# A third slab of weights interleaved with the first two, in a bank of its own

## The chip, the cores and the metric

The kernel runs on the 8 cores of one Trainium2 chip. Each core has a TensorE (matmuls), a VectorE, a ScalarE, a GpSimd and a SyncE that issues the transfers. The time is that of the slowest core, in microseconds (us) of the device; 300.87 us is the median of three runs of the kernel before (300.72 to 302.04).

## The reference

One inference step of a two-layer decoder: 2048 prompt tokens (256 of them on each core, with 144 earlier ones) and 8 x 8 sample tokens share one set of weights. The first layer mixes by window sums (pooling), the second by sliding-window attention with sinks; beside the mixer each layer has a cross-attention into 256 memory tokens. Cut to the part around the change:

```python
def rms_norm(x, g):                        # over the 1024 features
    return x * rsqrt(mean(x * x) + EPS) * g

z = rms_norm(x, norm_a) @ w_in_a           # 1024 -> 768 + 768 + 256 + 256
u, gp, qm, gm = split(z)                   # pool branch, its gate, memory query, its gate
yp = pool_mixer(u) * silu(gp)
ym = memory_branch(rms_norm(qm), gm, mem_k, mem_v)
x = x + concat(yp, ym) @ w_out_a
...                                        # second layer: the same with attention
```

The memory's keys and values are themselves `rms_norm(mem) @ w_mem_kv`.

## The kernel before, in words

Features lie on the 128 partitions, tokens along the free axis: 408 columns in the first layer (392 without the pool's own lead-in). The weights come as 58 **slabs** of 1024 x 128 (512 KB), eight blocks of 128 x 128 each, in the order of their names in `STEPS`: aq0 and aq1 are the memory queries of layer A, au0 to au5 its pool branch, am0 and am1 and ag0 to ag5 gates, m00 to m13 the memory's keys and values. Precision comes from splitting each float into a high and a low part: ScalarE writes the high part of a slab (`high`, `half_high`), VectorE the rest (`rest`, `half_rest`), and TensorE makes three passes over each block (`project`): 24 matmuls a slab. The tokens x and the memory tokens are split in the same way (`token_high` and `token_rest`; `memory_high` and `memory_rest`, which are the steps XM).

The row norm of x is applied late: the projection runs on the raw x times its gain, and the factor comes in when the sums are read. So the factors have a chain of their own. ScalarE squares x in four pieces (`token_squares`, two at the start and the steps SQ 2 and SQ 3), VectorE adds the squares (`half_sums`, `token_sums`), TensorE sums over the partitions (SX x, L601), VectorE makes variances of it (`variances`, L1111 to L1115), GpSimd takes the power -1/2 (L1435), and TensorE spreads the factors over all partitions (RB rx, `rstd_rows`, L609).

The order of the work is written out by hand. `STEPS` is a table of steps, and **each engine walks through it in order and does its own share of each step**; an engine whose next instruction waits does nothing behind it. A step `P name` is the projection of a slab on TensorE and its reading on ScalarE or VectorE. Preparing slabs runs ahead of it: at `P name`, ScalarE and VectorE note the slab three places further on (`coming`, AHEAD = 3), and split that slab when they come to the next step P. The lines of the table around the change:

```python
KW 28 | P aq0 | P aq1 | SQ 2 | SQ 3 | XM 0 | XM 1
P au0 | XM 2 | XM 3
P am0 | SX x
P m00 | RB rx | HS aq0 | EV au0 | EV am0
```

The first two slabs are handled apart. They come in two halves (four blocks each), their halves and the quarters of x alternate on SP's queue, and TensorE alternates between them, two blocks at a time (`PAIR`). Before the walk through the table ScalarE and VectorE run a fixed list: the halves of slabs 0 and 1, the quarters of x, slab 2 whole, the first two squares. SP issues the transfers in order; a slab's place among the four raw buffers comes free when the slab four places before it has been split, so slab 4 (m00) waits for slab 0.

The sums of most slabs go to the two banks of `ps_z` in turn (ring `Z`): the third user of a bank waits until the first has been read. The au and am0 sums are read only at the steps EV, behind RB rx. A further bank, `ps_h`, takes the row transposes (`head_rows`, steps HN) and, at the very end, slab bo2 (ring `Z2`).

Of the kernel before, what the change touches and what calls it, by code (L numbers as in the profile page):

```python
# [22 lines left out]
ALU = mybir.AluOpType  # L23
# [4 lines left out]
P = 128  # L28
D = 1024
KC = D // P  # L30
# [29 lines left out]
MB = [0, P]  # L60
PAIR, LATER = ("aq0", "aq1"), ("au0", "am0")
RAW_SLOTS, SPLIT_SLOTS, AHEAD, HEAD_SLOTS = 4, 3, 3, 3
# [43 lines left out]
STEPS = """  # L106
KW 28 | P aq0 | P aq1 | SQ 2 | SQ 3 | XM 0 | XM 1
P au0 | XM 2 | XM 3
P am0 | SX x
P m00 | RB rx | HS aq0 | EV au0 | EV am0  # L110
# [118 lines left out]
def build(nc, io):  # L229
    with ExitStack() as ctx:  # L230
# [6 lines left out]
        def sems(name, n):  # L237
            return [sem(f"{name}{i}") for i in range(n)]
# [77 lines left out]

        Z = Ring(sems("z_full", 2), sems("z_free", 2), [n for n in steps("P") if n not in MEM + [BO[2]]])
        Z2 = Ring(sems("z2_full", 1), sems("z2_free", 1), [BO[2]])

        def sums_of(name):  # L320

            ring = Z2 if name == BO[2] else Z
            return ring, ps_h if ring is Z2 else ps_z[:, Z.bank(name)]
# [12 lines left out]
            sem(n) for n in ("mem_done", "key_squares", "key_sums", "key_rstd", "keys_in", "values_in"))  # L336
        gains_in, first_in, first_high, first_low = sem("gains_in"), sems("first_in", 4), sem("first_high"), sem("first_low")
        consts_in = sem("consts_in")
# [23 lines left out]
        def loads(s):  # L362

            return s // RAW_SLOTS + (s % RAW_SLOTS > 1)

# [87 lines left out]
        def _(sp):  # L453
# [16 lines left out]
            def load_half(s, h):  # L470
                dma(raw[:, s, HALVES[h]], io["w"][s, :, HALVES[h]]).then_inc(first_in[2 * h + s], 16)

            load_half(0, 0)
            load_x(0)
            load_half(1, 0)
            load_x(1)
            load_half(0, 1)
            load_half(1, 1)
            load_x(2)
            load_x(3)  # L480
            load_slab(2)
            dma(tables[:, gains:early], io["tables"][:, gains:early]).then_inc(early_in, 16)
# [43 lines left out]
        def _(pe):  # L526
# [45 lines left out]
            def project(name, part=slice(0, KC)):  # L572
# [3 lines left out]
                if part.start == 0:  # L576
                    ring.wait_free(pe, name)
                    if ring is Z2:
                        H.wait_read(pe, NORMED[-1])
                    if name in PAIR:  # L580
                        pe.wait_ge(first_low, s + 1)
                    else:
                        pe.wait_ge(low_in, s + 1)
                order = [6, 7, *MIXED] if name in AO else [6, 7, 0, 1, 2, 3, 4, 5] if name in BO else list(range(KC))
                for i, kc in list(enumerate(order))[part]:
                    if name in FIRSTS:
                        wait_moving(name, kc)
                    if name in PAIR and kc == HALVES[1].start:
                        pe.wait_ge(low_in, s + 1)
# [185 lines left out]
            for kind, name in STEPS:  # L775
# [6 lines left out]
                elif kind == "PA":  # L782
                    project(name, slice(0, PART))
                elif kind == "P" and name == PAIR[0]:
                    for q in range(KC // 2):
                        for twin in PAIR:
                            project(twin, slice(2 * q, 2 * q + 2))
                elif kind == "P" and name not in PAIR:
                    project(name, slice(PART if ("PA", name) in STEPS else 0, KC))
# [29 lines left out]
        def _(act):  # L819
# [153 lines left out]
            def half_high(s, h):  # L973

                act.wait_ge(first_in[2 * h + s], 16)
                f(slabs[:, s, 0, HALVES[h]], raw[:, s, HALVES[h]], ACT.Copy).then_inc(high_in if h else first_high, 1)
# [3 lines left out]
            half_high(1, 0)  # L980
            token_high(1)
            half_high(0, 1)
            half_high(1, 1)
            token_high(2)
            token_high(3)
            high(2)
            token_squares(0)
            token_squares(1)
            coming = len(SLABS)
            for kind, name in STEPS:  # L990
# [4 lines left out]
                if kind == "P":  # L995
                    coming = SLAB[name] + AHEAD
                    if name == AQ[0]:
# [54 lines left out]
        def _(dve):  # L1052
# [75 lines left out]
            def pool_inputs(name):  # L1128
                c = AU.index(name)
                b = Z.wait_full(dve, name)  # L1130
                r = token_factors(name)
                ve.tensor_tensor(u[:, c, 0:UPROMPT], ps_z[:, b, 0:UPROMPT], r[:, 0:UPROMPT], ALU.mult)
                ve.tensor_tensor(u[:, c, USAMPLE:UW], ps_z[:, b, UPROMPT:NX], r[:, UPROMPT:NX], ALU.mult).then_inc(Z.free[b], 1)

# [196 lines left out]
            half_rest(1, 0)  # L1331
            token_rest(1)
            half_rest(0, 1)
            half_rest(1, 1)
            token_rest(2)
            token_rest(3)
            rest(2)
            half_sums(0)
# [91 lines left out]
        def _(pool):  # L1430
# [43 lines left out]
            def window_sums(c):  # L1474

                Z.wait_read(pool, AU[c])
                if c == 0:
# [192 lines left out]
```

## Time and profile before

| | |
|---|---|
| median of three runs | 300.87 us |
| profiled execution, its own time | 301.3 us |
| its span on the slowest core (core 2) | 299.5 us |
| spans of the eight cores | 296.5 to 299.5 us |
| busy: TensorE, VectorE, ScalarE, GpSimd | 97%, 65%, 50%, 32% |
| chain of waits: TensorE, VectorE, DMA, GpSimd, ScalarE | 76%, 9%, 4%, 3%, 3% |
| moved by DMA | 41.41 MB, 138 GB/s in the mean |

All times inside a profile are in us from the start of the core's span, on core 2 where no other is named. A row of a timeline has the start, the duration, the engine, the line of the kernel, the operation, what it writes and reads, and how many instructions of the kind were merged; in brackets the idle time of the engine before it, and what ended that. A wait for several things is put down to the last.

### The profile page before, as it was taken

What the parts mean: (1) busy time and instruction counts of PE and PEld (TensorE: products, weight loads), DVE (VectorE), ACT (ScalarE), POOL (GpSimd) and SP (SyncE); (2) the same over time, 40 slices, a digit from 0 to 9 for tenths busy, and PEclk for the clock granted to TensorE, in tenths of its full rate; (3) what the DMA queues carried; (4) which work ended last, traced back from release to release, by engine and by line L of the source; (5) the groups of instructions that cost most, each with busy time, mean ns of one, the idle gap of its engine ahead of it and who ended that gap; (6) DMA issues with size and microseconds to landing.
All of it is one profiled execution on the core that took longest, in us unless ns stands there. A gap on an engine that the chain in (4) does not pass through costs nothing.

```text
span 299.5 us, 5233 instructions; the slowest of 8 cores (296.5 to 299.5 us)
## 1 busy us (share of the span) xinstructions
PE 289.5 (97%) x1978; PEld 264.5 (88%) x1978; DVE 193.5 (65%) x379; ACT 151.1 (50%) x314; POOL 96.5 (32%) x101
## 2 busy tenths in 40 slices
PE   8789999999999999999999999999999999999996
PEld 8679789989888998769999999897899888898996
DVE  0667755767869557574645559757586688885651
ACT  2589273366643354244345543647736557663420
POOL 0000253729894020000222155035961663331000
PEclk9999999999999999999999999999999999999999
DMA  5999995193222642314334422444224214232391
GB/s 94 316 246 297 268 297 228 43 346 120 70 72 70 210 142 70 91 53 139 94 121 140 139 73 70 142 140 142 70 73 141 72 71 142 70 138 78 103 281 55
DMA packets 14825, 41.41 MB, mean 138 GB/s; under 512 B 2984, under 2 KB 4784, under 8 KB 14672
## 3 DMA queue, kind: packets, MB, share of 16 engines
q1 hardware_dynamic: 14800, 41.07, 43.4%
q8 instruction: 16, 0.26, 0.3%
q14 instruction: 9, 0.07, 0.1%
HBM read 38.57 MB, written 2.75 MB: 138 GB/s over the span
## 4 chain that ended last, share of the span: by engine, by line
PE 76%; DVE 9%; DMA 4%; POOL 3%; ACT 3%; issue 2%; SPq 2%; DVEq 0%; ACTq 0%; POOLq 0%
PE ps_z L591 51%; PE ps_s L556 7%; DMA raw_sb<-w 4%; PE ps_v L738 3%; PE ps_s L685 3%; PE ps_t L705 2%; PE ps_t L618 1%; PE ps_t L701 1%; DVE split_b_sb L1073 1%; POOL head_r_sb L1435 1%; DVE slabs_sb L1063 1%; PE ps_t L744 1%; PE ps_h L591 1%; DVE split_b_sb L1079 1%; DVE slabs_sb L1068 1%
## 5 line engine op out<-in xcount | busy, mean ns | idle before, releaser
L591 PE MATMUL ps_z<-split_a_sb,slabs_sb 128*128 128x392 f32 (+2 forms) x648 | 112.6, 330 | 3.7 <-DVE split_a_sb L1073 1.6
L591 PEld LDWEIGHTS ps_z<-split_a_sb,slabs_sb 128*128 128x128 f32 x648 | 106.1, 188 | 8.1 <-issue 3.7
L591 PE MATMUL ps_z<-split_b_sb,slabs_sb 128*128 128x264 f32 (+1 forms) x576 | 85.3, 306 | 0.7 <-DVE split_b_sb L1073 0.7
L591 PEld LDWEIGHTS ps_z<-split_b_sb,slabs_sb 128*128 128x128 f32 x576 | 81.8, 188 | 3.5 <-issue 2.3
L1063 DVE TENSOR_TENSOR slabs_sb<-raw_sb,slabs_sb 128x1024 fp32r<-128x1024 f32 x50 | 61.8, 1237 | 24.2 <-ACT slabs_sb L831 24.0
L831 ACT ACTIVATE slabs_sb<-raw_sb 128x1024 fp32r<-128x1024 f32 x50 | 52.7, 1053 | 16.7 <-PE ps_z L591 10.2
L1465 POOL TENSOR_TENSOR attn_sb<-attn_sb,inv_sb 128x512 f32<-128x512 f32 (+3 forms) x14 | 18.7, 1333 | 24.4 <-DVE inv_sb L1243 24.3
L556 PE MATMUL ps_s<-slabs_sb,split_b_sb 128*128 128x512 f32 x96 | 23.6, 397 | 0.0
L893 ACT ACTIVATE turned_sb<-gate_sb 128x392 f32<-128x392 f32 (+1 forms) x16 | 7.6, 478 | 26.9 <-DVE gate_sb L1138 26.9
L839 ACT ACTIVATE split_a_sb<-x_sb,tables_sb 128x408 fp32r<-128x408 f32 (+1 forms) x16 | 9.6, 626 | 22.3 <-DVE x_sb L1293 19.0
L556 PEld LDWEIGHTS ps_s<-slabs_sb,split_b_sb 128*128 128x128 f32 x96 | 17.5, 188 | 3.5
L1435 POOL TENSOR_TENSOR rq_b_sb<-rq_b_sb,power_sb 128x6 f32<-128x6 f32 x8 | 10.6, 1328 | 22.2 <-DVE rq_b_sb L1158 22.2
L1068 DVE SCALAR_TENSOR_TENSOR slabs_sb<-raw_sb,tables_sb,slabs_sb 128x512 fp32r<-128x512 f32 x16 | 14.4, 943 | 4.9 <-ACT slabs_sb L835 4.8
L1489 POOL TENSOR_TENSOR pool_area_sb<-pool_area_sb 128x423 f32<-128x423 f32 (+3 forms) x16 | 17.3, 1079 | 0.8
L1435 POOL TENSOR_TENSOR rstd_t_sb<-rstd_t_sb,power_sb 128x5 f32<-128x5 f32 (+2 forms) x3 | 4.2, 1388 | 41.1 <-DVE e_t_sb L1115 41.1
L948 ACT ACTIVATE attn_sb<-ps_s,low_sb,rq_b_sb 128x128 f32<-128x128 f32 (+1 forms) x32 | 15.0, 478 | 1.4 <-DVE low_sb L1219 1.4
L1293 DVE TENSOR_TENSOR x_sb<-ps_z,x_sb 128x392 f32<-128x392 f32 (+1 forms) x15 | 7.6, 504 | 11.0 <-PE ps_z L591 11.0
L1507 POOL TENSOR_TENSOR sum_x_sb<-attn_sb 128x392 f32<-128x392 f32 x1 | 1.0, 1027 | 34.5 <-ACT attn_sb L899 34.5
L1073 DVE SCALAR_TENSOR_TENSOR split_a_sb<-x_sb,tables_sb,split_a_sb 128x408 fp32r<-128x408 f32 (+1 forms) x16 | 9.7, 630 | 3.1 <-ACT split_a_sb L839 3.1
L1138 DVE SCALAR_TENSOR_TENSOR gate_sb<-ps_z,rstd_sb 128x392 f32<-128x392 f32 (+1 forms) x16 | 7.9, 496 | 5.9 <-PE ps_z L591 5.7
L835 ACT ACTIVATE slabs_sb<-raw_sb,tables_sb 128x512 fp32r<-128x512 f32 x16 | 10.6, 716 | 0.9 <-PE ps_z L591 0.9
L1213 DVE TENSOR_REDUCE top_sb<-ps_s 128x4 f32<-128x512 f32 (+1 forms) x11 | 10.3, 933 | 0.9 <-PE ps_s L685 0.6
(185 smaller groups left out, 367.3 us busy)
## 6 DMA issues: line engine op xcount, KB each, us to landing
raw_sb<-w SPq DMA_DIRECT2D x58, 512.0 KB, 3.5
x_sb<-x SPq DMA_DIRECT2D x4, 408.0 KB, 9.8
y<-x_sb SPq DMA_DIRECT2D x8, 132.0 KB
raw_sb<-w SPq DMA_DIRECT2D x4, 256.0 KB, 8.8
gate_sb<-memx SPq DMA_DIRECT2D x4, 256.0 KB, 14.2
attn_sb<-mem_rows SPq DMA_DIRECT2D x1, 1024.0 KB, 6.0
mixw_sb<-mix SPq DMA_DIRECT2D x1, 896.0 KB, 6.9
km_s_sb<-mem_ks SPq DMA_DIRECT2D x1, 512.0 KB, 9.4
```

The source lines that it names most:

```text
L556: last = mm(ps_s[:, tile], x_m[:, xs, kc, tile * P:(tile + 1) * P], slabs[:, s % SPLIT_SLOTS, ws, HALVES[j]].rearrange("p k n -> p (k n)") ...
L591: last = mm(bank[:, 0:n], slabs[:, s % SPLIT_SLOTS, ws, kc, :], src[:, xs, kc, col:col + n], start=(i == 0 and ws + xs == 0), stop=(i == K ...
L831: f(slabs[:, s % SPLIT_SLOTS, 0], raw[:, s % RAW_SLOTS], ACT.Copy).then_inc(high_in, 1)
L835: return f(slabs[:, s % SPLIT_SLOTS, 0, HALVES[j]], raw[:, s % RAW_SLOTS, HALVES[j]], ACT.Copy, scale=tb("gain_m")[:, 2 * MEM.index(SLABS[ ...
L948: last = f(attn[:, i, e, 0:2 * BLK - first], ps_s[:, e // 2, (e % 2) * 256 + first:(e % 2 + 1) * 256], ACT.Exp, bias=low[:, i, e:e + 1], s ...
L1063: ve.tensor_tensor(slabs[:, s % SPLIT_SLOTS, 1], raw[:, s % RAW_SLOTS], slabs[:, s % SPLIT_SLOTS, 0].bitcast(F32), ALU.subtract).then_inc( ...
L1068: return ve.scalar_tensor_tensor(slabs[:, s % SPLIT_SLOTS, 1, HALVES[j]], raw[:, s % RAW_SLOTS, HALVES[j]], tb("gain_m")[:, 2 * MEM.index( ...
L1073: ve.scalar_tensor_tensor(dst[:, 1, kc, :], src, gains[:, kc:kc + 1], dst[:, 0, kc, :].bitcast(F32), ALU.mult, ALU.subtract).then_inc(sign ...
L1213: own(ve.tensor_reduce(top[:, i, :], by_keys, AX.X, ALU.max))
L1435: return tt(a, a, power[:, 0:a.shape[1]], ALU.pow)
L1465: tt(p_, p_, r, ALU.mult).then_inc(attn_in, 1)
L1489: own(tt(dst[:, start:UW], src[:, start:UW], src[:, start - half:UW - half], ALU.add))
```

## The change

The pool slab au0 joins the first two. It comes in halves too, which alternate with those of the others and with the quarters of x; TensorE takes its twelve parts of two blocks in a list (`FIRST_PARTS`); its sums go to `ps_h` by the ring `Z2`, and the first row transpose waits until they are read. In the table `P au0` moves up behind `P aq1`, ahead of SQ 2, and XM 2 and XM 3 move into am0's line. ScalarE's fixed list ends with the high part of slab 3 (am0), which no longer belongs to a step; slab 4 is then split on ScalarE and VectorE at `P au0`.

```diff
-PAIR, LATER = ("aq0", "aq1"), ("au0", "am0")
+FIRST_SLABS, LATER = ("aq0", "aq1", "au0"), ("au0", "am0")
+FIRST_PARTS = [("aq0", 0), ("aq1", 0), ("aq0", 1), ("aq1", 1), ("au0", 0), ("au0", 1), ("aq0", 2), ("aq1", 2), ("aq0", 3), ("aq1", 3),
+               ("au0", 2), ("au0", 3)]
...
-KW 28 | P aq0 | P aq1 | SQ 2 | SQ 3 | XM 0 | XM 1
-P au0 | XM 2 | XM 3
-P am0 | SX x
+KW 28 | P aq0 | P aq1 | P au0 | SQ 2 | SQ 3 | XM 0 | XM 1
+P am0 | XM 2 | XM 3 | SX x
...
-        Z = Ring(sems("z_full", 2), sems("z_free", 2), [n for n in steps("P") if n not in MEM + [BO[2]]])
-        Z2 = Ring(sems("z2_full", 1), sems("z2_free", 1), [BO[2]])
+        Z = Ring(sems("z_full", 2), sems("z_free", 2), [n for n in steps("P") if n not in MEM + [AU[0], BO[2]]])
+        Z2 = Ring(sems("z2_full", 1), sems("z2_free", 1), [AU[0], BO[2]])
...
@@ sync
             load_half(0, 0)
             load_x(0)
             load_half(1, 0)
             load_x(1)
+            load_half(2, 0)
             load_half(0, 1)
+            load_x(2)
             load_half(1, 1)
-            load_x(2)
             load_x(3)
-            load_slab(2)
+            load_half(2, 1)
...
@@ tensor
                 pe.wait_ge(head_widened, NORM[name] + 1)
                 H.wait_free(pe, name)
+                if name == AQ[0]:
+                    Z2.wait_read(pe, AU[0])
...
-                elif kind == "P" and name == PAIR[0]:
-                    for q in range(KC // 2):
-                        for twin in PAIR:
-                            project(twin, slice(2 * q, 2 * q + 2))
-                elif kind == "P" and name not in PAIR:
+                elif kind == "P" and name == FIRST_SLABS[0]:
+                    for first, q in FIRST_PARTS:
+                        project(first, slice(2 * q, 2 * q + 2))
+                elif kind == "P" and name not in FIRST_SLABS:
...
@@ scalar (the fixed list; vector's changes alike, without the last line)
             half_high(0, 0)
             token_high(0)
             half_high(1, 0)
             token_high(1)
+            half_high(2, 0)
             half_high(0, 1)
+            token_high(2)
             half_high(1, 1)
-            token_high(2)
             token_high(3)
-            high(2)
+            half_high(2, 1)
             token_squares(0)
             token_squares(1)
+            high(3)
             coming = len(SLABS)
...
                 if kind == "P":
-                    coming = SLAB[name] + AHEAD
+                    if name != FIRST_SLABS[0]:
+                        coming = SLAB[name] + AHEAD
```

The rest follows from it: semaphores for six halves instead of four, the count of loads of a raw buffer, and the readers of au0 (VectorE's `pool_inputs`, GpSimd's `window_sums`), which take its bank by `sums_of`.

## Rows read from the trace of the kernel before

**Rows 1.** Cores: span and mean granted TensorE clock.

```profile
core 2: 299.5 us, clock 1.000
...
core 4: 298.1 us, clock 1.000
```

**Rows 2.** Chain of waits, core 2, to 40 us: start, duration, what.

```profile
23.55 1.69 ACT attn_t_sb L855 x2
...
33.77 1.55 POOL rstd_t_sb L1435
```

**Rows 3.** Timeline of core 2, TensorE, to 36 us.

```profile
13.71 6.99 PE L591 MATMUL ps_z<-split_a_sb,slabs_sb 128*128 128x392 f32 x36 [0.44 <-DVE split_a_sb L1073]
21.92 8.98 PE L591 MATMUL ps_z<-split_a_sb,slabs_sb 128*128 128x408 f32 x48 [1.22 <-ACT turned_sb L886]
30.74 1.17 PE L601 MATMUL ps_v<-ones_sb,sum_x_sb 128*128 128x1 f32 x10
31.77 2.99 PE L556 MATMUL ps_s<-slabs_sb,split_b_sb 128*128 128x512 f32 x12
35.36 0.76 PE L609 MATMUL ps_v<-tables_sb,rstd_t_sb 128*128 128x128 f32 x5 [0.60 <-POOL rstd_t_sb L1435]
```

**Rows 4.** Timeline of core 2, ScalarE, 18 to 28 us.

```profile
18.40 1.06 ACT L831 ACTIVATE slabs_sb<-raw_sb 128x1024 fp32r<-128x1024 f32 x1 [0.73 <-DMA raw_sb<-w]
...
21.76 1.06 ACT L831 ACTIVATE slabs_sb<-raw_sb 128x1024 fp32r<-128x1024 f32 x1
22.70 0.49 ACT L884 ACTIVATE head_sq_sb<-ps_z 128x392 f32<-128x392 f32 x1
...
23.55 1.68 ACT L855 ACTIVATE attn_t_sb<-x_sb 128x816 f32<-128x816 f32 x2
25.10 1.35 ACT L844 ACTIVATE split_b_sb<-gate_sb 128x256 fp32r<-128x256 f32 x4
26.33 1.34 ACT L835 ACTIVATE slabs_sb<-raw_sb,tables_sb 128x512 fp32r<-128x512 f32 x2
27.56 1.34 ACT L844 ACTIVATE split_b_sb<-gate_sb 128x256 fp32r<-128x256 f32 x4
```

**Rows 5.** Timeline of core 2, VectorE, 25 to 34 us.

```profile
25.26 1.01 DVE L1304 TENSOR_TENSOR attn_t_sb<-attn_t_sb 128x816 f32<-128x816 f32 x1 [1.18 <-ACT attn_t_sb L855]
...
27.85 1.42 DVE L1079 TENSOR_TENSOR split_b_sb<-gate_sb,split_b_sb 128x256 fp32r<-128x256 f32 x4
29.19 1.41 DVE L1068 SCALAR_TENSOR_TENSOR slabs_sb<-raw_sb,tables_sb,slabs_sb 128x512 fp32r<-128x512 f32 x2
30.51 1.42 DVE L1079 TENSOR_TENSOR split_b_sb<-gate_sb,split_b_sb 128x256 fp32r<-128x256 f32 x4
31.86 1.41 DVE L1068 SCALAR_TENSOR_TENSOR slabs_sb<-raw_sb,tables_sb,slabs_sb 128x512 fp32r<-128x512 f32 x2
33.18 0.16 DVE L1111 TENSOR_SCALAR rstd_t_sb<-ps_v 128x5 f32<-128x5 f32 x1
```

**Rows 6.** SP's slab 4; DMA issues at 14.5:15 and 10:11: KB each, us to landing.

```profile
14.84 0.33 SPq L459 DMA_DIRECT2D raw_sb<-w  x1
...
raw_sb<-w SPq DMA_DIRECT2D x1, 512.0 KB, 11.1
...
gate_sb<-memx SPq DMA_DIRECT2D x2, 256.0 KB, 14.2
```

**Rows 7.** Timeline of core 4, TensorE and ScalarE.

```profile
9.39 4.54 PE L591 MATMUL ps_z<-split_a_sb,slabs_sb 128*128 128x392 f32 x24
...
33.88 0.76 PE L609 MATMUL ps_v<-tables_sb,rstd_t_sb 128*128 128x128 f32 x5 [0.62 <-POOL rstd_t_sb L1435]
...
26.33 1.34 ACT L835 ACTIVATE slabs_sb<-raw_sb,tables_sb 128x512 fp32r<-128x512 f32 x2 [1.41 <-DMA raw_sb<-w]
```

**Rows 8.** Timeline of core 6, ScalarE: slab 4.

```profile
25.25 1.34 ACT L835 ACTIVATE slabs_sb<-raw_sb,tables_sb 128x512 fp32r<-128x512 f32 x2 [0.46 <-DMA raw_sb<-w]
```

**Rows 9.** Timeline of core 7, ScalarE: slab 4.

```profile
23.75 1.34 ACT L835 ACTIVATE slabs_sb<-raw_sb,tables_sb 128x512 fp32r<-128x512 f32 x2 [0.43 <-DMA raw_sb<-w]
```

More of the change, by code:

```diff
@@ L314, in build @@
         ps_h = ctx.enter_context(nc.psum_tensor("ps_h", [P, 512], F32))
-        Z = Ring(sems("z_full", 2), sems("z_free", 2), [n for n in steps("P") if n not in MEM + [BO[2]]])
-        Z2 = Ring(sems("z2_full", 1), sems("z2_free", 1), [BO[2]])
+        Z = Ring(sems("z_full", 2), sems("z_free", 2), [n for n in steps("P") if n not in MEM + [AU[0], BO[2]]])
+        Z2 = Ring(sems("z2_full", 1), sems("z2_free", 1), [AU[0], BO[2]])
         def sums_of(name):
-            ring = Z2 if name == BO[2] else Z
+            ring = Z2 if name in Z2.at else Z
             return ring, ps_h if ring is Z2 else ps_z[:, Z.bank(name)]
@@ L336, in build @@
             sem(n) for n in ("mem_done", "key_squares", "key_sums", "key_rstd", "keys_in", "values_in"))
-        gains_in, first_in, first_high, first_low = sem("gains_in"), sems("first_in", 4), sem("first_high"), sem("first_low")
+        gains_in, first_in, first_high, first_low = sem("gains_in"), sems("first_in", 6), sem("first_high"), sem("first_low")
         consts_in = sem("consts_in")
@@ L362, in loads @@
         def loads(s):
-            return s // RAW_SLOTS + (s % RAW_SLOTS > 1)
+            return s // RAW_SLOTS + (s % RAW_SLOTS > 2)
         def head_blocks(name):
@@ L470, in load_half @@
             def load_half(s, h):
-                dma(raw[:, s, HALVES[h]], io["w"][s, :, HALVES[h]]).then_inc(first_in[2 * h + s], 16)
+                dma(raw[:, s, HALVES[h]], io["w"][s, :, HALVES[h]]).then_inc(first_in[3 * h + s], 16)
             load_half(0, 0)
@@ L577, in project @@
                     ring.wait_free(pe, name)
-                    if ring is Z2:
+                    if name == BO[2]:
                         H.wait_read(pe, NORMED[-1])
-                    if name in PAIR:
+                    if name in FIRST_SLABS:
                         pe.wait_ge(first_low, s + 1)
@@ L587, in project @@
                         wait_moving(name, kc)
-                    if name in PAIR and kc == HALVES[1].start:
+                    if name in FIRST_SLABS and kc == HALVES[1].start:
                         pe.wait_ge(low_in, s + 1)
@@ L973, in half_high @@
             def half_high(s, h):
-                act.wait_ge(first_in[2 * h + s], 16)
+                act.wait_ge(first_in[3 * h + s], 16)
                 f(slabs[:, s, 0, HALVES[h]], raw[:, s, HALVES[h]], ACT.Copy).then_inc(high_in if h else first_high, 1)
@@ L1129, in pool_inputs @@
                 c = AU.index(name)
-                b = Z.wait_full(dve, name)
+                ring, bank = sums_of(name)
+                b = ring.wait_full(dve, name)
                 r = token_factors(name)
-                ve.tensor_tensor(u[:, c, 0:UPROMPT], ps_z[:, b, 0:UPROMPT], r[:, 0:UPROMPT], ALU.mult)
-                ve.tensor_tensor(u[:, c, USAMPLE:UW], ps_z[:, b, UPROMPT:NX], r[:, UPROMPT:NX], ALU.mult).then_inc(Z.free[b], 1)
+                ve.tensor_tensor(u[:, c, 0:UPROMPT], bank[:, 0:UPROMPT], r[:, 0:UPROMPT], ALU.mult)
+                ve.tensor_tensor(u[:, c, USAMPLE:UW], bank[:, UPROMPT:NX], r[:, UPROMPT:NX], ALU.mult).then_inc(ring.free[b], 1)
             def gate_half(name):
@@ L1332, in _ @@
             token_rest(1)
+            half_rest(2, 0)
             half_rest(0, 1)
+            token_rest(2)
             half_rest(1, 1)
-            token_rest(2)
             token_rest(3)
-            rest(2)
+            half_rest(2, 1)
             half_sums(0)
@@ L1474, in window_sums @@
             def window_sums(c):
-                Z.wait_read(pool, AU[c])
+                sums_of(AU[c])[0].wait_read(pool, AU[c])
                 if c == 0:
```

## The prediction

> **What bounds the kernel now.** First the cores: the kernel ends when the slowest of eight ends, here core 2, 1.4 us behind core 4; the granted clock is 1.000 on both [rows 1]. The profiled execution took 301.3 us, 1.8 more than core 2's span of 299.5, and lies 0.4 above the median of the three runs, 300.87. I work in differences of spans and add them to the median.
>
> Then the chain of waits of core 2. From 35.36 us on nearly all of its long pieces are TensorE; before that it runs through ScalarE's squares, VectorE's sums and GpSimd's power [rows 2]. So I read each engine's timeline up to 36 us. TensorE [rows 3] has a hole of 1.22 us before slab au0, which waits for ScalarE to read aq0's bank: the hole that the change goes at. But TensorE also waits, at 35.36, for GpSimd's row factors (RB rx). Behind that point the span lasts 299.5 - 35.36 = 264.1 us on core 2 and 298.1 - 33.88 = 264.2 on core 4 [rows 1, 3, 7]. So **the start of RB rx sets the end of the kernel, one for one**, and what TensorE does before it counts only if it moves that start.
>
> RB rx starts 2.18 us behind the variances on VectorE (33.18) [rows 5]. VectorE reaches these in the order that the step table gives it, and ScalarE, which releases it, works in the order of the same table [rows 4, 5]. So the question is what the change does to these two orders.
>
> **The change, part by part.**
>
> *TensorE, first slabs.* Eight parts of six matmuls become twelve, and nothing waits for a bank any more. 48 matmuls (au0 and am0) take 30.74 - 21.92 = 8.82 us, 0.184 each [rows 3]. The first two parts stay. From 13.71 on, with no holes, aq0's last part ends after 42 matmuls, at 21.44; aq1's at 22.54; au0 at 24.75; am0 at 29.17. Before, am0 ended at about 30.74. So TensorE is 1.6 us early at the end of am0. The operands are there: the second half of slab 2 is the last of the same bytes as before, landed by 18.40 when ScalarE began slab 2 [rows 4], and is wanted at 23.6 (12 matmuls before au0's end). x's last quarter now comes a half slab (256 KB) later, but still ahead of that; its matmuls begin at 20.3.
>
> *Bank of the row transposes.* au0's sums stay in ps_h until VectorE reads them behind RB rx. The new wait, of aq0's row transpose, stands two memory slabs (2 x 2.99 us) [rows 3] behind RB rx, with slab m03 queued behind it; the read needs only RB rx's copy ahead of it. I take nothing; without that cover it would be the read itself, under a microsecond. Each bank wait of ps_z gets easier, which no hole behind 35.36 can pay back [rows 3]. SP's queue gets one more issue, while transfers land 11 to 14 us behind theirs [rows 6]: nothing.
>
> *ScalarE's order.* This carries the sum. Slab am0's high part now comes ahead of the reads of aq0 and aq1, but waits for aq0's last matmul: about 21.5. Then 0.94 for it (21.76 to 22.70) and 0.85 for each of the two heads (22.70 to 23.55) [rows 4]: ScalarE is free at 24.1. What comes next is new. With `P au0` moved into the first line, the step that prepares **slab m00 (slab 4) stands ahead of the squares SQ 2 and SQ 3 and of XM 0 and XM 1**, on ScalarE and on VectorE. Before, 2.8 us of other work lay between the second head and it (23.55 to 26.33) [rows 4]. Slab 4 was issued at 14.84 and landed 11.1 us later, at 25.94 [rows 6]: hidden before, bare now. ScalarE stands from 24.1 to 25.94, and the squares with it.
>
> Nor does the landing move. Slab 4's issue waits for the second half of slab 0, which VectorE now does one half slab (0.69 us) later. But the last quarters of the memory tokens, issued ahead of it at about 10 us, land 14.2 us later, past 24 [rows 6], so slab 4 waits in the queue anyway. If the landing did follow the issue it would cost 0.7; if it came on every core as early as on core 7 (23.75) [rows 9], up to 2.6 us less on core 4; I take nothing, as the queue's rows say.
>
> *From the landing to RB rx,* by core 2's own steps [rows 4, 5]: slab 4's high part 1.23 (26.33 to 27.56); SQ 2 and 3, 1.55, and 0.16 until VectorE starts on them (23.55 to 25.26); three sums 2.59 (25.26 to 27.85); XM 0 and 1, 1.34; slab 5's rest 1.32; XM 2 and 3, 1.35; variances, power and release 2.18. Slab 4's rest lies beside the squares. Sum 11.72 us.
>
> Core 2: 25.94 + 11.72 = 37.66, against 35.36: **+2.3 us**. TensorE's 1.6 us are lost in two holes: am0 ends at 29.17, while the sums come 5.53 behind the landing, at 31.5; and m00 ends some 2.2 us before RB rx.
>
> Core 4: there ScalarE waited for slab 4 before as well, 1.41 us to 26.33, and RB rx came 7.55 later, at 33.88 [rows 7]. Now 26.33 + 11.72 = 38.05, **+4.2 us**: work that lay ahead of the landing is put behind it. Core 4's span becomes 298.1 + 4.2 = 302.3, core 2's 301.8. Core 6, the latest of the others, gets slab 4 at 25.25 [rows 8], so RB rx at 37.0 and a span of about 301.2. The slowest becomes core 4: 302.3 - 299.5 = **+2.8 us**, so 300.87 + 2.8 = **303.7 us**.
>
> *Everything behind RB rx* moves with it. The memory rows' transfer, and slab 8 behind it on SP's queue, wait for the sums, which come 3.6 us later on core 2 (31.5 for 27.85) [rows 5]; slab 8 (am1) is wanted behind the four memory slabs, at least 4 x 2.99 us [rows 3] after m00's start, which comes later itself. I take nothing; the other end is the 3.6 us less the 2.3 by which all moves, 1.3.
>
> *TensorE's clock.* Both cores show 1.000 with holes of up to 1.22 us on core 2 [rows 1, 3]. On core 4 TensorE starts at 9.39 [rows 7]; 96 matmuls later it is 27.05, and the sums come at 31.9: a hole of 4.8 us, which no row before shows. The range is from nothing to m00's and m01's matmuls at half the clock, 2.99 us more for each [rows 3], of which 2.2 lie in the hole before RB rx: up to 3.8. A gain is excluded, the clock being full already. I take nothing, nearest to the holes that rows show. The Trainium skill (TensorE: Matmul & The Clock Gate, section "Part 1: The HAM clock gate") has the engine fall from 2.4 to 1.2 GHz when it idles long enough; no row here shows it. By that rule the sum would be at the first rival's.
>
> **The rivals.** *The clock falls in the new holes.* For it: 4.8 us of idle on core 4. Against: the shadow of 2.2 us, and that core 2 has only 2.3 of idle. Price 0.8 (m00 alone) to 3.8 (m01 too), 2.3 in the middle: 306.0 us. Chance 0.15.
>
> *Slab 4 lands in time,* since its place in the queue differs from what one execution shows. Then ScalarE's own order decides: on core 2 24.1 + 11.72 = 35.9, +0.5, and 301.4 us. For it: core 7 had it at 23.75. Against: three cores got it past 25 [rows 6 to 8]. Chance 0.12.
>
> *TensorE's front decides, and the kernel gets faster.* If the squares and sums were done early, RB rx would start at m00's end: 29.17 + 1.03 + 2.99 = 33.19, 2.2 us sooner: 298.7 us. It decides where slab 4 has landed, and ScalarE is free, 11.72 before that, by 21.5. For it: the hole of 1.22 goes. Against: RB rx waits for GpSimd already [rows 3], and both conditions miss by over 2.5 us. Chance 0.06.
>
> *Nothing moves,* 300.9 us, if the two effects cancel on the slowest core: 0.04.
>
> **How the numbers follow.** The forecast has 0.63, with 302.4 to 304.7 as its own range (the landing's bounds, and that another core may be the latest). The range of 8 in 10 takes in the slab that lands in time (301.4) and of the clock's cases those nearest to m00 alone (304.5), some third: 301.2 to 305.2; left out are the rest of them, the third rival and the fourth. Half a per cent, about what a measurement of this kernel tells from no change, is 1.5 us. Slower than 302.4: the forecast nearly whole and the clock, 0.77. Within: 0.17. Faster than 299.4: the third rival, 0.06.
>
> **What would show it.** Right: in the changed kernel ScalarE waits for the DMA of slab 4 ahead of the second pair of squares; TensorE has no hole between 13.7 and the end of am0, then two holes of over 2 us, before the sums and before RB rx; RB rx starts past 37 us on the slowest core; the rest lasts 264 us as before. Wrong: RB rx earlier than 35.4; a landing before 24.1; or a granted clock below 1.

## The result: 1.5% slower, outside the range by 0.3 us

The changed kernel takes **305.51 us** (median of five runs, 304.88 to 305.77) beside 301.05 for the kernel before on the same chip: a ratio of **1.0146, 95% interval 1.0125 to 1.0166**, +4.5 us. The forecast was 303.7 us, range 301.2 to 305.2. The direction and the path were as forecast; the size was not. A few executions of the kernels below fell into a slower state, in which a whole die shows a lower granted clock; medians and ratios leave them out.

The profiled execution took 304.88 us, 1.9 more than its span. The cores (span, mean granted TensorE clock), to hold against [rows 1]:

```profile
core 0: 300.8 us, clock 0.994
...
core 2: 300.4 us, clock 0.994
core 3: 303.0 us, clock 0.989
core 4: 300.2 us, clock 0.994
```

No core has the full clock any more, and the slowest is now core 3: 303.0 us, 3.5 more than the slowest before. Its TensorE timeline (columns as in [rows 3]):

```profile
24.43 4.52 PE L593 MATMUL ps_z<-split_a_sb,slabs_sb 128*128 128x392 f32 x24 [0.72 <-DVE slabs_sb L1069]
32.03 2.29 PE L603 MATMUL ps_v<-ones_sb,sum_x_sb 128*128 128x1 f32 x10 [3.09 <-DVE sum_x_sb L1320]
34.19 4.81 PE L558 MATMUL ps_s<-slabs_sb,split_b_sb 128*128 128x512 f32 x12
38.84 0.71 PE L611 MATMUL ps_v<-tables_sb,rstd_t_sb 128*128 128x128 f32 x5
...
40.19 3.02 PE L558 MATMUL ps_s<-slabs_sb,split_b_sb 128*128 128x512 f32 x12
```

The old hole ahead of au0 (1.22 us, [rows 3]) is gone; am0 ends at 28.94 (32.03 - 3.09). Then TensorE stands for 3.09 us until VectorE has the sums of the squares. And m00's twelve matmuls, 2.99 us before [rows 3], take 4.81. There is one more wait on this core, 0.72 us ahead of am0 (24.43), for VectorE's rest of slab 3. RB rx starts at 38.84, with no wait ahead of it, and behind it the span lasts 303.0 - 38.84 = 264.16 us: as before. ScalarE on the same core, against [rows 4]:

```profile
21.96 1.06 ACT L834 ACTIVATE slabs_sb<-raw_sb 128x1024 fp32r<-128x1024 f32 x1 [1.46 <-DMA raw_sb<-w]
...
24.15 0.60 ACT L889 ACTIVATE turned_sb<-ps_z,tables_sb 128x392 f32<-128x392 f32 x1
26.39 1.34 ACT L838 ACTIVATE slabs_sb<-raw_sb,tables_sb 128x512 fp32r<-128x512 f32 x2 [1.65 <-DMA raw_sb<-w]
27.64 1.65 ACT L858 ACTIVATE attn_t_sb<-x_sb 128x816 f32<-128x816 f32 x2
29.19 1.32 ACT L847 ACTIVATE split_b_sb<-gate_sb 128x256 fp32r<-128x256 f32 x4
30.41 1.32 ACT L838 ACTIVATE slabs_sb<-raw_sb,tables_sb 128x512 fp32r<-128x512 f32 x2
```

Slab 3's high part (21.96) had to wait 1.46 us for its transfer here, so the wait ahead of am0 follows from a landing, too. After the second head (24.15) ScalarE waits 1.65 us for the DMA of slab 4, and the second pair of squares (27.64) stands behind slab 4's high part. On all eight cores it now waits there, 1.24 to 2.38 us. VectorE and GpSimd, against [rows 5]:

```profile
29.32 1.01 DVE L1311 TENSOR_TENSOR attn_t_sb<-attn_t_sb 128x816 f32<-128x816 f32 x1
...
31.90 1.42 DVE L1085 TENSOR_TENSOR split_b_sb<-gate_sb,split_b_sb 128x256 fp32r<-128x256 f32 x4
...
35.91 0.15 DVE L1117 TENSOR_SCALAR rstd_t_sb<-ps_v 128x5 f32<-128x5 f32 x1
```

```profile
36.49 1.54 POOL L1443 TENSOR_TENSOR rstd_t_sb<-rstd_t_sb,power_sb 128x5 f32<-128x5 f32 x1 [35.65 <-DVE e_t_sb L1121]
```

The variances come at 35.91, 9.52 us behind slab 4's landing; the forecast's parts for the same way add up to 9.54. GpSimd's power ends at 38.03; the forecast would have RB rx at 26.39 + 11.72 = 38.11. It starts at 38.84 because m00 is late. The granted clock of the same core (windows in us; busy time of PE, PEld, DVE, ACT, POOL, then the clock, DMA share and GB/s):

```profile
28.00:30.00 2.00, 0.95 (x6) 0.62 (x4) 1.87 (x3) 2.00 (x5) 0.00 (x0) 1.00 0.29 119
30.00:32.00 2.00, 0.00 (x0) 0.00 (x0) 1.93 (x4) 2.00 (x6) 0.00 (x0) 0.81 0.00 0
32.00:34.00 2.00, 1.97 (x10) 1.97 (x10) 2.00 (x6) 2.00 (x6) 0.00 (x0) 0.50 0.00 0
34.00:36.00 2.00, 2.00 (x6) 1.66 (x7) 2.00 (x6) 0.18 (x1) 0.00 (x0) 0.50 0.69 250
36.00:38.00 2.00, 2.00 (x6) 1.57 (x5) 1.62 (x5) 0.00 (x0) 1.51 (x1) 0.50 0.98 365
38.00:40.00 2.00, 2.00 (x16) 1.75 (x15) 0.00 (x0) 0.42 (x1) 0.03 (x1) 0.98 0.96 288
```

TensorE ends am0 at 28.94, has nothing until 32.03, and the clock falls from 1.00 to 0.50 (2.4 to 1.2 GHz) inside the hole; m00 runs wholly at 0.50. The Trainium skill (TensorE: Matmul & The Clock Gate, section "Part 1: The HAM clock gate") says that the engine falls from 2.4 to 1.2 GHz when it has been idle long enough; this trace agrees that it falls, with 0.50 behind a hole of 3.09 us; the runs below show it fall behind shorter pauses as well.

On six of the eight cores the clock's fall costs nothing. TensorE of core 0 in the changed kernel:

```profile
30.55 1.28 PE L603 MATMUL ps_v<-ones_sb,sum_x_sb 128*128 128x1 f32 x10 [3.32 <-DVE sum_x_sb L1320]
31.69 4.58 PE L558 MATMUL ps_s<-slabs_sb,split_b_sb 128*128 128x512 f32 x12
36.60 0.76 PE L611 MATMUL ps_v<-tables_sb,rstd_t_sb 128*128 128x128 f32 x5 [0.33 <-POOL rstd_t_sb L1443]
...
38.01 3.02 PE L558 MATMUL ps_s<-slabs_sb,split_b_sb 128*128 128x512 f32 x12
```

Slab 4's high part starts at 24.91 there, RB rx at 36.60: 11.69 us, where the forecast had 11.72. The clock falls only once m00 runs (1.00 from 31 to 32 us, 0.58 in the next). m00 takes 4.58, but ends before GpSimd does, so RB rx still waits 0.33 us for the factors. On six cores the distance is 11.69 or 11.70; on cores 1 and 3, where the clock was at 0.50 before m00 began, it is 12.17 and 12.45. Behind RB rx come 264.1 to 264.5 us on seven cores and 265.3 on core 5, where TensorE once waits 0.87 us for VectorE.

### The profile page after: what moved, and what is told of

It reads as the page before. It is cut to its first block, busy times and chain, and to the rows that moved or that the text cites. A ratio compares the mean times of both kernels' runs of the same rounds, so it can differ in the third digit from the quotient of the medians.

```text
span 303.0 us, 5237 instructions; the slowest of 8 cores (300.2 to 303.0 us)
## 1 busy us (share of the span) xinstructions
PE 291.6 (96%) x1978; PEld 266.7 (88%) x1978; DVE 193.3 (64%) x380; ACT 151.4 (50%) x315; POOL 96.5 (32%) x101
## 4 chain that ended last, share of the span: by engine, by line
PE 78%; DVE 8%; DMA 7%; POOL 2%; issue 2%; ACT 1%; SPq 1%; DVEq 0%; ACTq 0%
PE ps_z L593 51%; PE ps_s L558 8%; DMA raw_sb<-w 4%; PE ps_v L742 3%; PE ps_s L689 3%; DMA x_sb<-x 3%; PE ps_t L709 2%; PE ps_t L620 1%; PE ps_t L705 1%; DVE split_b_sb L1079 1%; POOL head_r_sb L1443 1%; PE ps_t L748 1%; DVE slabs_sb L1069 1%; PE ps_h L593 1%; PE ps_v L603 1%
## 5 line engine op out<-in xcount | busy, mean ns | idle before, releaser
L593 PE MATMUL ps_z<-split_a_sb,slabs_sb 128*128 128x392 f32 (+2 forms) x624 | 107.8, 329 | 2.5 <-DVE split_a_sb L1079 1.1
L593 PEld LDWEIGHTS ps_z<-split_a_sb,slabs_sb 128*128 128x128 f32 x624 | 101.8, 188 | 6.4 <-issue 3.6
L1069 DVE TENSOR_TENSOR slabs_sb<-raw_sb,slabs_sb 128x1024 fp32r<-128x1024 f32 x49 | 60.6, 1236 | 25.9 <-ACT slabs_sb L834 25.9
L834 ACT ACTIVATE slabs_sb<-raw_sb 128x1024 fp32r<-128x1024 f32 x49 | 51.6, 1054 | 19.9 <-PE ps_z L593 10.2
L558 PE MATMUL ps_s<-slabs_sb,split_b_sb 128*128 128x512 f32 x96 | 25.4, 420 | 0.0
L558 PEld LDWEIGHTS ps_s<-slabs_sb,split_b_sb 128*128 128x128 f32 x96 | 18.9, 203 | 4.0
L1497 POOL TENSOR_TENSOR pool_area_sb<-pool_area_sb 128x423 f32<-128x423 f32 (+3 forms) x16 | 16.2, 1011 | 0.8
```

The costliest lines, as they stand in the source:

```text
L558: last = mm(ps_s[:, tile], x_m[:, xs, kc, tile * P:(tile + 1) * P], slabs[:, s % SPLIT_SLOTS, ws, HALVES[j]].rearrange("p k n -> p (k n)") ...
L593: last = mm(bank[:, 0:n], slabs[:, s % SPLIT_SLOTS, ws, kc, :], src[:, xs, kc, col:col + n], start=(i == 0 and ws + xs == 0), stop=(i == K ...
L834: f(slabs[:, s % SPLIT_SLOTS, 0], raw[:, s % RAW_SLOTS], ACT.Copy).then_inc(high_in, 1)
L1069: ve.tensor_tensor(slabs[:, s % SPLIT_SLOTS, 1], raw[:, s % RAW_SLOTS], slabs[:, s % SPLIT_SLOTS, 0].bitcast(F32), ALU.subtract).then_inc( ...
L1497: own(tt(dst[:, start:UW], src[:, start:UW], src[:, start - half:UW - half], ALU.add))
```

## The experiments

The theory: the order makes the loss. Slab m00's split stands ahead of the squares, so the row factors wait for slab 4's landing. The rivals: the clock makes it, or the late landing by itself, or the interleaving. Each run is compared with the kernel before on its own chip; the chips differ, so ratios and not times are to be held against each other.

### The table alone, and the rest without the table

First the changed kernel with the old lines of the table:

```diff
-KW 28 | P aq0 | P aq1 | P au0 | SQ 2 | SQ 3 | XM 0 | XM 1
-P am0 | XM 2 | XM 3 | SX x
+KW 28 | P aq0 | P aq1 | SQ 2 | SQ 3 | XM 0 | XM 1
+P au0 | XM 2 | XM 3
+P am0 | SX x
```

> The changed kernel with the three lines of the step table as they were before: slab 4 is split behind the squares again; the interleaving, the halves of slab 2 and the bank stay. Theory 1, the order (the squares stand behind slab 4's landing, 11.7 us from there to RB rx): the loss goes, RB rx comes 7.6 us behind the landing or by ScalarE's own order, between 33.9 and 36 us; time 300.5 to 301.7 us, no hole over 1.5 us ahead of SX x, granted clock 1.00. Theory 2, the interleaving itself costs (later quarters of x, the bank, slab 3 behind aq0's end): the time stays near 305 us. Theory 1 with the hole of au0 as a gain after all: below 300 us, which I don't expect, since RB rx is not set by TensorE.

Measured: 303.21 us, ratio 1.0035 (1.0008 to 1.0061). RB rx starts at 34.4 to 36.6 on the eight cores (36.0 to 38.8 in the changed kernel). So about three quarters of the loss lie in the moved lines. What is left has the interleaving, and yet is no faster than before, where a time within 0.2% of it and a whole clock were expected. TensorE of core 3:

```profile
24.06 4.45 PE L594 MATMUL ps_z<-split_a_sb,slabs_sb 128*128 128x392 f32 x24
28.35 1.17 PE L604 MATMUL ps_v<-ones_sb,sum_x_sb 128*128 128x1 f32 x10
30.79 4.52 PE L559 MATMUL ps_s<-slabs_sb,split_b_sb 128*128 128x512 f32 x12 [1.27 <-DVE slabs_sb L1075]
35.50 0.76 PE L612 MATMUL ps_v<-tables_sb,rstd_t_sb 128*128 128x128 f32 x5 [0.20 <-POOL rstd_t_sb L1444]
```

There is no hole ahead of the sums at 28.35 any more, but m00 now waits for VectorE's rest of slab 4, and the clock falls here too: 0.66 in the stretch of 30 to 32 us and 0.50 in that of 32 to 34. TensorE's early front is lost, one step further on. But it is not TensorE that sets RB rx here: on core 7, where m00 ran at full speed (3.02 us), RB rx comes 9.03 us behind slab 4's high part, and on core 3, with the slow m00, it is 9.03 as well. What is later is ScalarE: it begins the first squares at 16.95 to 19.58 us (16.01 to 19.36 in the kernel before) and slab 4's high part at 25.33 to 27.58 (23.73 to 26.33), after waits for the halves of the slabs and the quarters of x. How much of that is the interleaving and how much the execution, one profile of each does not tell.

Then the converse: the kernel before with the new lines of the table, and nothing else of the change.

```diff
-KW 28 | P aq0 | P aq1 | SQ 2 | SQ 3 | XM 0 | XM 1
-P au0 | XM 2 | XM 3
-P am0 | SX x
+KW 28 | P aq0 | P aq1 | P au0 | SQ 2 | SQ 3 | XM 0 | XM 1
+P am0 | XM 2 | XM 3 | SX x
```

> The kernel before with only the two new lines of the step table: P au0 ahead of SQ 2. TensorE's order is that of before, its am0 ends at about 31 us. Theory 1, the order: RB rx 11.7 us behind slab 4's landing, 36 to 38.1 us; 303 to 304.5 us. Since TensorE's hole ahead of SX x is then only about 1 us, its clock should stay at 1.00. So what is left to the changed kernel's 305.5 us is the clock's share (rival): up to 1.5 us. Theory 2, the interleaving costs: about 301 us, no change.

Measured: 307.29 us, ratio 1.0158 (1.0099 to 1.0217, from four executions): a loss as large as the whole, without any interleaving. It is more than the order alone was expected to make, as the clock fell here too, on seven cores, and on core 2 slab 4 came as late as 27.64. Slab 4's high part to RB rx is 11.69 to 11.71 us on seven cores, 12.79 on the eighth. In the changed kernel the clock fell ahead of m00 or in it; here on four cores it fell later, with another price. TensorE of core 7:

```profile
31.75 2.99 PE L555 MATMUL ps_s<-slabs_sb,split_b_sb 128*128 128x512 f32 x12
36.66 0.76 PE L608 MATMUL ps_v<-tables_sb,rstd_t_sb 128*128 128x128 f32 x5 [1.92 <-POOL rstd_t_sb L1434]
37.25 1.26 PE L617 MATMUL ps_t<-tables_sb,head_sq_sb 128*128 128x2 f32 x8
38.38 5.47 PE L555 MATMUL ps_s<-slabs_sb,split_b_sb 128*128 128x512 f32 x12
...
44.89 2.99 PE L555 MATMUL ps_s<-slabs_sb,split_b_sb 128*128 128x512 f32 x12
```

m00 ran at full speed (2.99), then TensorE waited 1.92 us for the factors, and m01 took 5.47 instead of 2.99. That lies behind RB rx, so it has no cover: 304.1 - 36.66 = 267.4 us are left behind RB rx where it was 264.2. **Ahead of RB rx a fall of the clock is mostly covered; behind it, it cost 3.2 us on these four cores.**

### Keeping the clock up

`KW n` issues 2n filler matmuls of 128 columns. First in the first hole alone:

```diff
-P am0 | XM 2 | XM 3 | SX x
+P am0 | XM 2 | XM 3 | KW 12 | SX x
```

> The changed kernel with 12 of the keep-warm matmuls (24 in the trace, about 2.4 us) between am0 and SX x, where TensorE stands 2.2 to 3.7 us. The clock's share: if the half clock behind the hole costs, RB rx comes 11.7 us behind the landing on every core instead of 11.7 to 12.4, and the time falls by 0.3 to 0.8 us, to about 304.8 us. If the clock carries a large part of the loss: 303 us or less. If the matmuls don't hold the clock or nothing hangs on it: no change, 305.5 us.

Measured: 306.95 us, ratio 1.0139 (1.0099 to 1.0178): no gain that shows, where 0.3 to 0.8 us were expected. The first hole got shorter (1.70 us on core 1, for 3.35 in the changed kernel), but now the second one, ahead of RB rx, brought the clock down: on four cores m01 took 5.0 to 5.5 us, with 267.3 to 267.5 behind RB rx. Only core 3 kept a clock of 1.000, and there it was 264.15. So fillers went into both holes, into a bank that is free at the time:

```diff
-P am0 | XM 2 | XM 3 | SX x
-P m00 | RB rx | HS aq0 | EV au0 | EV am0
+P am0 | XM 2 | XM 3 | KW 14 | SX x
+P m00 | KW 9 | RB rx | HS aq0 | EV au0 | EV am0
...
-                    mm(ps_s[:, 1, 0:P], ones[:, :], ones[:, :], start=True, stop=True, skip_group_check=True)
+                    mm(ps_t[:, 0, 0:P], ones[:, :], ones[:, :], start=True, stop=True, skip_group_check=True)
```

> The changed kernel with keep-warm matmuls in both holes, 14 ahead of SX x (about 2.8 us) and 9 between m00 and RB rx (about 1.9 us), written to a bank that nobody uses then. Theory, the order alone is what I forecast (RB rx 11.7 us behind the landing, 2.8 us) and the rest of the loss is the clock, which fell in m00 or in m01: the granted clock stays at 1.00, m01 takes 2.99 us on all cores, the ratio falls from 1.015 to 1.008 to 1.011. If the clock's part is nothing: 1.014 to 1.016.

Measured: 305.20 us, ratio 1.0128 (1.0084 to 1.0171), between the two expectations. In its profile the clock is 0.999 or 1.000 on all cores. TensorE of core 6, where slab 4 came last:

```profile
28.57 3.29 PE L776 MATMUL ps_t<-ones_sb 128*128 128x128 f32 x28
32.17 1.28 PE L603 MATMUL ps_v<-ones_sb,sum_x_sb 128*128 128x1 f32 x10 [0.32 <-DVE sum_x_sb L1320]
33.30 3.01 PE L558 MATMUL ps_s<-slabs_sb,split_b_sb 128*128 128x512 f32 x12
...
38.22 0.76 PE L611 MATMUL ps_v<-tables_sb,rstd_t_sb 128*128 128x128 f32 x5
```

m00 is back at 3.01 us and RB rx stands where the factors put it: 11.69 us behind slab 4's high part, and 11.69 to 11.71 on the other cores. With the clock whole, the loss is still 1.3%. To have the clock's share directly, the changed kernel and this one ran once more, side by side:

> The changed kernel once more, as the yardstick for the two runs beside it on one chip. Both theories: 1.0125 to 1.0166 of before. Where the clock falls in m00 the rest behind RB rx stays at 264.2 us; where it falls in m01, as it did in the table-only run, the rest of that core is 267.4 us and its RB rx comes no later.

> The changed kernel with filler matmuls in both holes of TensorE, beside the changed kernel itself. Theory A (the order makes nearly all of the loss, the clock little, as its fall lies in the hole ahead of RB rx): 0 to 0.3% below the changed kernel, ratio to before 1.012 to 1.015. Theory B (the clock makes a good part of it): 0.5 to 1% below the changed kernel, ratio 1.005 to 1.010.

Measured: 305.66 us, ratio 1.0163 (1.0132 to 1.0194), and 304.62 us, ratio 1.0128 (1.0103 to 1.0153). The difference, 0.35% or some 1.0 us, a little above what was expected if the order makes nearly all of the loss, is an estimate of the clock's share; the two intervals overlap, so the times alone don't show it. The rows do show a price. TensorE of core 3 in the first of the two:

```profile
34.01 5.47 PE L558 MATMUL ps_s<-slabs_sb,split_b_sb 128*128 128x512 f32 x12
39.28 1.14 PE L611 MATMUL ps_v<-tables_sb,rstd_t_sb 128*128 128x128 f32 x5
```

Slab 4's high part starts at 26.21 there. In this profile RB rx starts 12.8 to 13.1 us behind slab 4's high part on the three slowest cores, 1.1 to 1.4 more than the 11.7 of the order, as m00 took 5.15 to 5.47 us there; core 7, with slab 4 as early as 24.50, pays 1.1 as well. In the second one core lost its clock again, so the estimate is low if anything: on core 4 the fillers ended 1.57 us ahead of the sums, m00 took 4.59, and the fillers behind it delayed RB rx, which came 13.21 us behind slab 4's high part.

### Slab 4 earlier

Slab 4 is issued ahead of the memory tokens:

```diff
             load_slab(3)
+            load_slab(4)
...
-            for s in range(4, len(SLABS)):
+            for s in range(5, len(SLABS)):
```

> The changed kernel with slab 4 issued ahead of the memory tokens on SP's queue, so that it lands some 2 to 3 us earlier (about 22.7) and the memory tokens later (up to 26). Theory 1, the landing is what ScalarE stands for: it is free at 22 to 24.7 us and then does not wait; RB rx 34.5 to 36.5 us, the time 302 to 303.3 us. If ScalarE's order alone (and not the landing) makes the loss: no change from 305.5 us. If the transfers as a whole bound it: no change either, with the wait moved to XM 0.

Measured: 304.90 us, ratio 1.0080 (1.0046 to 1.0113). ScalarE no longer waits for slab 4 on any core (high part at 22.7 to 24.4). From there to RB rx are again 11.69 to 11.71 us, so RB rx starts at 34.4 to 36.1: not quite half of the loss is back. The clock takes a part of that away: on core 5, the slowest, m01 took 5.47 us, and 267.35 are left behind RB rx. Then with fillers as well, so that landing and clock are both out (the fillers' bank as above):

```diff
-P am0 | XM 2 | XM 3 | SX x
-P m00 | RB rx | HS aq0 | EV au0 | EV am0
+P am0 | XM 2 | XM 3 | KW 14 | SX x
+P m00 | KW 9 | RB rx | HS aq0 | EV au0 | EV am0
```

> The changed kernel with slab 4 issued ahead of the memory tokens and filler matmuls in both holes: landing and clock both taken out, the order alone left. Forecast from the steps: ScalarE free at 24.1, slab 4 landed by then, so RB rx at about 24.1 + 11.7 = 35.8 on the slowest core, rest 264.2 on all of them, span about 300.0 against 299.5 of the kernel before: ratio 1.000 to 1.005. If the order of the squares were not the cause but only the landing and the clock, RB rx would come ahead of 33.5 and the ratio lie under 0.995.

Measured: 303.22 us, ratio 1.0081 (1.0061 to 1.0100), where 1.000 to 1.005 was expected; 264.1 to 264.3 us behind RB rx on all cores, clock 0.999 or 1.000, but RB rx 13.4 to 13.7 us behind slab 4's high part. The fillers themselves are in the way. TensorE and GpSimd of core 0:

```profile
28.34 3.29 PE L777 MATMUL ps_t<-ones_sb 128*128 128x128 f32 x28
31.47 1.17 PE L604 MATMUL ps_v<-ones_sb,sum_x_sb 128*128 128x1 f32 x10
32.50 2.99 PE L559 MATMUL ps_s<-slabs_sb,split_b_sb 128*128 128x512 f32 x12
35.33 2.17 PE L777 MATMUL ps_t<-ones_sb 128*128 128x128 f32 x18
```

```profile
33.86 1.54 POOL L1444 TENSOR_TENSOR rstd_t_sb<-rstd_t_sb,power_sb 128x5 f32<-128x5 f32 x1 [33.02 <-DVE e_t_sb L1122]
```

GpSimd has the factors at 33.86 + 1.54 = 35.40, but the fillers begun at 35.33 are in front, and RB rx starts at 37.34. Without them, and with the clock still whole, it would come 1.9 us sooner: a span of 299.6 on this core, the slowest, about that of the slowest core before. So the order would cost next to nothing where slab 4 has landed in time: the loss needs both, the order and the late landing. That is worked out, not run. The run meant for it had fewer fillers (`KW 5` and `KW 8`):

> As the run before it with slab 4 first and fillers, but with fewer fillers (10 matmuls instead of 28 ahead of the sums, 16 instead of 18 ahead of RB rx), since the 28 ended 2.1 us behind VectorE's sums and so delayed RB rx themselves. Theory A: no filler in the way and no fall of the clock, RB rx 11.7 us behind slab 4's high part, 34.4 to 36.1 on the eight cores, rest 264.2, largest span about 300.0, ratio 1.000 to 1.004: the order alone costs next to nothing once the landing is early. Theory B (the sums' place costs by itself): as with slab 4 first alone, ratio 1.006 to 1.010, with RB rx later than 36 on several cores.

Measured: ratio 1.0064 (1.0010 to 1.0118), an interval that takes in most of both expectations, so it decides nothing. On this chip the kernel before had a mean granted clock below 1 on every core as well; in the profile it is 0.957 to 0.972 on six cores, and the other two (0.990 and 0.991) show 11.68 and 11.70 us from slab 4's high part to RB rx.

### The squares out of the way

If the order is the cause, the squares ahead of the slabs should turn the loss into a gain. The changed kernel with all four squares in ScalarE's fixed list, ahead of slab 3's high part. `P au0`, and with it slab 4's split, also goes back behind the sums and XM 0 and XM 1, and SX x moves ahead of XM 2 and XM 3:

```diff
-KW 28 | P aq0 | P aq1 | P au0 | SQ 2 | SQ 3 | XM 0 | XM 1
-P am0 | XM 2 | XM 3 | SX x
+KW 28 | P aq0 | P aq1 | SQ 3 | XM 0 | XM 1
+P au0
+P am0 | SX x | XM 2 | XM 3
...
-            token_squares(0)
-            token_squares(1)
+            for pair in range(4):
+                token_squares(pair)
...
-                elif kind == "SQ":
-                    token_squares(int(name))
```

> The changed kernel with x's squares taken out of the landing's way: all four pieces in ScalarE's fixed list, ahead of slab 3 (am0); in the table the sums (SQ 3) and XM 0 and 1 stand ahead of P au0, and SX x ahead of XM 2 and 3. Theory, RB rx is set by the chain squares, sums, variances, and this stood behind the landing: now the sums are done by about 26, SX x comes at the end of am0 (about 29), RB rx directly behind m00 at 32.5 to 34.5 us, bound by TensorE and by slab 4's rest (landing + 2.8, then m00); the time is 298.5 to 300.5 us on the scale of 301.05 for before, a ratio of 0.992 to 0.998. If the interleaving itself costs something else, it stays above before: ratio over 1.002.

Measured: **299.59 us, ratio 0.9951 (0.9926 to 0.9977): faster than both kernels**. TensorE of core 1:

```profile
22.59 4.45 PE L594 MATMUL ps_z<-split_a_sb,slabs_sb 128*128 128x392 f32 x24
26.88 1.17 PE L604 MATMUL ps_v<-ones_sb,sum_x_sb 128*128 128x1 f32 x10
27.91 2.99 PE L559 MATMUL ps_s<-slabs_sb,split_b_sb 128*128 128x512 f32 x12
30.74 0.71 PE L612 MATMUL ps_v<-tables_sb,rstd_t_sb 128*128 128x128 f32 x5
```

No hole is left between au0 and RB rx on this core: the sums wait for no one, m00 follows at once, and RB rx follows on m00's end. (On cores 0, 4 and 6 am0 waits 0.4 to 0.9 us for VectorE's rest of slab 3.) The gain belongs to the three moves together; no run has the squares alone. RB rx starts at 30.7 to 33.1 on the eight cores (32.2 to 35.4 in the kernel before), and the clock is 0.999 or 1.000. Not all of it reaches the end: on core 4, the slowest, 266.06 us are left behind RB rx, as TensorE waits 1.73 us at 53.83 for VectorE, after ScalarE had waited 3.67 and 3.27 us for slabs.

The same on the kernel before, without the interleaving:

```diff
-KW 28 | P aq0 | P aq1 | SQ 2 | SQ 3 | XM 0 | XM 1
-P au0 | XM 2 | XM 3
-P am0 | SX x
+KW 28 | P aq0 | P aq1 | SQ 3 | XM 0 | XM 1
+P au0
+P am0 | SX x | XM 2 | XM 3
...
-            token_squares(0)
-            token_squares(1)
+            for pair in range(4):
+                token_squares(pair)
...
-                elif kind == "SQ":
-                    token_squares(int(name))
```

> The kernel before with the same early squares and table, without the interleaving: aq0's and aq1's reads then stand 1.5 us later on ScalarE, and au0 waits for aq0's bank, so TensorE's hole ahead of au0 grows from 1.2 to some 2.7 us. If RB rx's chain was all that bound before, this is as fast as the early squares with the interleaving (ratio 0.992 to 0.998); if TensorE's front then binds, it is 1.5 us behind that, ratio 0.997 to 1.003. It tells what the interleaving is worth by itself once the sums are out of the way.

Measured: 303.08 us, ratio 1.0073 (1.0044 to 1.0102), slower than the 0.997 to 1.003 expected. On core 5, the slowest:

```profile
13.08 6.87 PE L591 MATMUL ps_z<-split_a_sb,slabs_sb 128*128 128x392 f32 x36 [0.33 <-DVE split_a_sb L1071]
23.59 11.69 PE L591 MATMUL ps_z<-split_a_sb,slabs_sb 128*128 128x408 f32 x48 [3.64 <-ACT turned_sb L886]
35.12 1.17 PE L601 MATMUL ps_v<-ones_sb,sum_x_sb 128*128 128x1 f32 x10
```

Here au0 waits 3.64 us for ScalarE to read a bank, and TensorE's front is what binds. So with this order the interleaving is worth 1.0073 / 0.9951, about 1.2%; part of that is the longer wait that the early squares themselves make without it (3.64 us for 1.22 in [rows 3]). Last, the fast version with slab 4 issued first and two of the memory's steps moved:

```diff
-KW 28 | P aq0 | P aq1 | SQ 3 | XM 0 | XM 1
-P au0
+KW 28 | P aq0 | P aq1 | SQ 3
+P au0 | XM 0 | XM 1
...
+            load_slab(4)
...
-            for s in range(4, len(SLABS)):
+            for s in range(5, len(SLABS)):
```

> The early squares together with slab 4 issued ahead of the memory tokens, and XM 0 and 1 behind slab 4 in the table. If slab 4's landing still bounds m00 with the early squares, this gains on them by up to 1 us; if TensorE's front or the memory tokens bound, it is the same or up to 1.5 us slower (m00 then waits for the tokens' parts). I expect no difference beyond 0.5 us.

Measured: 299.73 us, ratio 0.9954 (0.9930 to 0.9977): the same, as expected. Once the sums don't stand behind slab 4, its landing has no price that shows.

## Why the prediction was wrong, step by step

*RB rx sets the end, one for one:* right. 264.1 to 264.6 us lie behind it on most cores of all kernels; the exceptions have a place each (m01 slow, one wait for VectorE at 53 to 59 us, or, in the last run with fillers, a clock that is low throughout).

*TensorE early by 1.6 us, and that lost in two holes:* right in the main for the front (am0 ended at 27.76 on core 2, where 29.17 was forecast, and at 28.94 on core 3) and for the hole ahead of the sums (2.20 to 3.74 us). It was not free of holes up to am0's end, as the forecast had it: it took slab 3 for landed, and on cores 3 and 5 slab 3 was late and am0 waited 0.72 and 0.30 us. That cost nothing, as the sums came later still. The hole ahead of RB rx was forecast at 2.2 us and measured at 1.92 where the clock was whole, as in the table alone; in the changed kernel itself the slow m00 filled most or all of it.

*Slab 4's landing goes bare, and 11.72 us follow:* right. All eight cores wait for the DMA, and the distance is 11.68 to 11.71 us in five kernels, wherever TensorE is not late itself.

*The latest landing, 26.33:* the number was right for the profiled execution (26.39), but on another core, so luck had a part in it. Core 4, which was to be the slowest with 302.3 us, took 300.2. The forecast gave each core its own landing of the kernel before; cores 2 and 4 got theirs at 24.39 and 24.27, core 3 at 26.39 for 25.12. A slab's landing is not a property of the core.

*TensorE's clock, "I take nothing, nearest to the holes that rows show":* **this step failed.** The clock fell on all eight cores, which the forecast itself had named as a sign of being wrong. The rows could show 1.000 only for holes of up to 1.22 us between wide matmuls, and the forecast itself worked out holes up to four times as long; to take them at nothing was to lean on the nearest row across a distance that the row said nothing of. Its price, put at nothing, was 0.75 us on the slowest core of the profile, 1.1 to 1.4 on the slowest three of another execution, and some 1.0 by the estimate from the two kernels side by side. The first rival, with m00 alone, had 0.8. It was no alternative to the forecast but came on top of it, and with the clock below 1 on every core a chance of 0.15 was far too low.

The sum then reads: the slowest span grew by 3.5 us, not 2.8, and the 0.7 are the clock's. The rest of the miss is in the levels. The profile of before lay 0.43 above its median, and that of the changed kernel 0.63 below its own (304.88 for 305.51); 2.8 + 0.7 + 1.06 gives 4.6, and the median moved by 305.51 - 300.87 = 4.6. What made the 0.63 is not shown, as one execution alone was profiled. Both a later landing and a dearer clock are at hand: another execution of the same kernel had a landing of 26.68, one of the table alone one of 27.64, and m00 took up to 5.47 us. Before, ScalarE was busy until 26.33 on core 2 whatever slab 4 did; once the wait is bare, the latest of eight landings counts in full in every execution. The range took the landing's bounds from one execution of eight cores, and its upper end was too near.

*Rivals two and three:* slab 4 landed late as said. That TensorE's front could decide, 298.7 us, failed on the conditions named for it; with the squares taken early RB rx followed on m00's end, and the time was 299.59.

What stays open is how the clock chooses: of cores with nearly the same holes some lose it ahead of m00, some ahead of m01, and core 0 of the table alone, or core 7 with the old table, not at all. No run tells these apart.

## What to carry to other kernels

A table that several engines walk through is a change to each of their orders: before moving a step, look up which transfer it puts at the head of which queue, and what stands behind it. Where a wait goes bare, take the latest landing of several executions, not of one, and ask whether the hole that it makes on TensorE has a row with a granted clock; if no row is as long, price the slow clock into the forecast rather than into a rival. A faster front pays only when the chain that it runs ahead of, here the sums of the squares, is moved forward with it.

## What the runs showed of the hardware

The clock fell in shorter holes than expected: on core 3 with the old table, after ten one-column matmuls (1.17 us) and 1.27 us of waiting, it went to 0.50, and m00 took 4.52 us instead of 2.99; on core 7 of the same run, after the same sums and 1.28 us, it stayed at 1.00, and m00 took 3.02. [rows 1, 3] have a hole of 1.22 us between wide matmuls with a mean clock of 1.000. And the fall could come after work had begun again: with the table alone, core 7 waited 1.92 us and started RB rx at 36.66 with the clock at 1.00; it was 0.86 from 37 to 38 us, and 0.50 behind that, through most of m01.
